# Part of an expert lookup moved from VectorE to GpSimd, between the gathers

### Which function is being tuned?

```python
s1 = einsum('thd,nd->thn', q[:, :, 0], key1); s2 = einsum('thd,nd->thn', q[:, :, 1], key2)
v1, i1 = top_k(s1, 16); v2, i2 = top_k(s2, 16)
cand_s = (v1[..., :, None] + v2[..., None, :]).reshape(T, 8, 256)
cand_i = (i1[..., :, None] * 128 + i2[..., None, :]).reshape(T, 8, 256)
best_s, pos = top_k(cand_s, 16)
expert = take_along_axis(cand_i, pos, axis=-1)
gate = softmax(best_s)
u = take(down, expert, axis=0)
act = gelu(einsum('thed,td->the', u, t))
out = einsum('the,thed->td', gate * act, take(up, expert, axis=0))
```

### What was edited?

In the prompt tiles the table of candidate expert numbers is built on GpSimd, ahead of gather 108 of the tile before. For heads 4 to 7 and ranks 8 to 15, VectorE still compares positions, now all at once and into buffers of their own; GpSimd multiplies by the table and sums by halving additions, in six steps ahead of gathers 114 to 119, and copies the numbers out ahead of gather 120. VectorE waits for the table before its first lookup, and the next tiles' use of the borrowed buffers waits for GpSimd. The sample tile stays as it was. Some semaphores are merged to make room.

```diff
@@ route_vector: where the table of candidate expert numbers was built
-            link(dve.tensor_scalar(f[:, :, 0, :], f[:, :, 0, :], 128.0, None, ALU.mult))
-            for dst, src in ((cand, v), (cidx, f)):
-                at = 0
-                slots.upto(55 if dst is cand else 56)
-                for a, n, b, w in CAND:
-                    ... one addition for each of the 14 entries of CAND
+            scaled = dve.tensor_scalar(f[:, :, 0, :], f[:, :, 0, :], 128.0, None, ALU.mult)
+            if t:
+                link.hold(scaled, index_in)
+            else:
+                link(scaled)
+            slots.upto(55)
+            last = pairs_of(dve, cand, v)
+            slots.upto(56)
+            if not t:
+                last = pairs_of(dve, cidx, f)
             link.hold(last, passed)
...
-            link(dve.tensor_copy(posf, pos))
+            if t:
+                link(dve.tensor_copy(posf, pos))
+                for n in range(2):
+                    shape = [P, 2, 8, NCAND]
+                    dve.tensor_tensor(low_ranks[n], iota[:, :].unsqueeze(1).unsqueeze(1).to_broadcast(shape),
+                                      posf[:, 4 + 2 * n:6 + 2 * n, 8:16].unsqueeze(3).to_broadcast(shape), ALU.is_equal)\
+                       .then_inc(ranks_in.sem, 1)
+                dve.wait_ge(index_ready.sem, index_ready.due(t - 1, 1))
+            else:
+                link(dve.tensor_copy(posf, pos))
...
+                if t and mark >= 65:
+                    continue
                 slots.upto(mark)
...
-            link.hold(dve.tensor_copy(expert[:, t % 2, :], expf.rearrange("p h k -> p (h k)")), handed)
+            found = expert[:, t % 2, :].rearrange("p (h k) -> p h k", k=TOPK)
+            if t:
+                slots.upto(66)
+                dve.tensor_copy(found[:, 0:4, :], expf[:, 0:4, :])
+                link.hold(dve.tensor_copy(found[:, 4:8, 0:8], expf[:, 4:8, 0:8]), handed)
+            else:
+                link.hold(dve.tensor_copy(found, expf), handed)
@@ on GpSimd, called before the gather of slot s while tile t - 1's rows are gathered
+INDEX_AT, SEARCH_AT = 108, 114
+            def search(pool, t, s):
+                link = Link(pool, pool_link, t - 1)
+                link.n = (s > INDEX_AT) + (0, 1, 2, 7, 8, 9, 14)[max(0, min(s - SEARCH_AT, 6))]
+                if s == INDEX_AT:
+                    pool.wait_ge(index_in.sem, index_in.due(t - 1, 1))
+                    link.hold(pairs_of(pool, cidx, halves(f16)), index_ready)
+                if SEARCH_AT <= s < SEARCH_AT + 6:
+                    n, step = divmod(s - SEARCH_AT, 3)
+                    h, at_rank = slice(4 + 2 * n, 6 + 2 * n), low_ranks[n]
+                    if step == 0:
+                        pool.wait_ge(ranks_in.sem, ranks_in.due(t - 1, n + 1))
+                        link(pool.tensor_tensor(at_rank, at_rank, cidx[:, h, :].unsqueeze(2)
+                                                .to_broadcast([P, 2, 8, NCAND]), ALU.mult))
+                    for left in ((), (50,), (25, 13, 7, 4))[step]:
+                        n_of, keep = left // 2, left - left // 2
+                        link(pool.tensor_tensor(at_rank[:, :, :, 0:n_of], at_rank[:, :, :, 0:n_of],
+                                                at_rank[:, :, :, keep:left], ALU.add))
+                    if step == 2:
+                        link(pool.tensor_tensor(expf[:, h, 8:16].unsqueeze(3), at_rank[:, :, :, 0:1],
+                                                at_rank[:, :, :, 1:2], ALU.add))
+                if s == SEARCH_AT + 6:
+                    found = expert[:, t % 2, :].rearrange("p (h k) -> p h k", k=TOPK)
+                    link.hold(pool.tensor_copy(found[:, 4:8, 8:16], expf[:, 4:8, 8:16]), pool_handed)
+                    link.close()
...
                         pool.wait_ge(used.sem, used.due(u, on.index(old) + 1 + credit)).then_inc(passed.sem, 1)
+                    if t < T:
+                        search(pool, t + 1, s)
                     pool.indirect_dma_start(rows[:, g % RING, :], None, A["experts"],
```

More of the change, by code:

```diff
@@ L53 @@
 DVE_LINKS_SAMPLE = 46
-ROUTE_LINKS = 41
+ROUTE_LINKS, ROUTE_LINKS_SAMPLE = 35, 41
 END_LINKS = 4
@@ L133, in prepare @@
         proj_done = signal("proj_done")
-        act_evac = signal("act_evac")
-        dve_evac = signal("dve_evac")
+        evacuated = signal("evacuated")
         zeroed = signal("zeroed")
@@ L176, in _ @@
                 sp.dma_start(dst, src).then_inc(later_loaded.sem, 16)
-            sp.wait_ge(act_evac.sem, 3)
-            sp.wait_ge(dve_evac.sem, 3)
+            sp.wait_ge(evacuated.sem, PGROUPS)
             sp.dma_start(out[P + SEQ:P + TOKENS, 0:P_RWKV], p_sample).then_inc(stored.sem, 16)
@@ L208, in _ @@
                     if evacuations(j - 2, 0):
-                        ins.then_inc(act_evac.sem, 1)
+                        ins.then_inc(evacuated.sem, 1)
         @block.vector
@@ L232, in _ @@
                     if evacuations(j - 2, 1):
-                        ins.then_inc(dve_evac.sem, 1)
+                        ins.then_inc(evacuated.sem, 1)
         @block.tensor
@@ L270 @@
 MARKS = 71
+INDEX_AT, SEARCH_AT = 108, 114
+POOL_LINKS = 16
 BEGIN, LAST, END = 6, 7, MARKS + 4
@@ L529, in mix_and_route @@
         i16 = i16f.bitcast(U32)
-        pos, posf, expf = (part(fac, 768 + n * 128, (8, TOPK)) for n in range(3))
-        pos = pos.bitcast(U32)
+        pos = part(fac, 768, (8, TOPK)).bitcast(U32)
+        low_ranks = [part(buf, 0, (2, 8, NCAND)) for buf in (p_cur, bk)]
+        posf, expf = (part(y, 256 + n * 128, (8, TOPK)) for n in range(2))
         gsum = part(fac, 1160, (2, 8))
@@ L543, in mix_and_route @@
         consts = flag("mix_consts")
-        copied = flag("copied")
+        out_stored = flag("out_stored")
         ones_ready = flag("ones_ready")
-        late_consts = flag("late_consts")
         tile_end = flag("mix_tile_end", 3, 4)
@@ L593, in mix_and_route @@
         s_loaded = flag("s_loaded")
-        s_stored = flag("s_stored")
         gn_var = flag("gn_var")
@@ L632, in mix_and_route @@
         sexp = flag("sexp")
-        route_link = flag("route_dve_link", ROUTE_LINKS)
-        passed = flag("dve_passed")
+        route_link = flag("route_dve_link", ROUTE_LINKS, ROUTE_LINKS_SAMPLE)
+        passed = flag("wait_passed")
+        index_in = flag("index_in")
+        index_ready = flag("index_ready")
+        ranks_in = flag("ranks_in", 2)
+        pool_handed = flag("pool_handed")
+        pool_link = flag("pool_link", POOL_LINKS)
         handed = flag("handed")
         row_in = [flag(f"row_in{r}", 16) for r in range(RING)]
-        row_free = flag("row_free")
         dotted = flag("dotted", SLOTS)
@@ L727, in mix_scalar @@
             slots.upto(7)
+            if t >= 2:
+                act.wait_ge(pool_handed.sem, pool_handed.due(t - 2, 1))
             for n, dst in enumerate((arT[:, :, 0:P], arT[:, :, P:2 * P], bT, kT)):
@@ L846, in mix_vector @@
             dve.wait_ge(exps_ready.sem, exps_ready.due(t, 4))
+            if t >= 2:
+                dve.wait_ge(pool_handed.sem, pool_handed.due(t - 2, 1))
             if sample:
@@ L1345, in route_tensor, with pairs_of @@
             scores(3)
+        def pairs_of(eng, dst, src):
+            at = 0
+            for a, n, b, w in CAND:
+                out = dst[:, :, at:at + n * w]
+                if n == 1:
+                    last = eng.tensor_tensor(out, src[:, :, 1, b:b + w],
+                                             src[:, :, 0, a:a + 1].to_broadcast([P, 8, w]), ALU.add)
+                else:
+                    last = eng.tensor_tensor(out, src[:, :, 0, a:a + n],
+                                             src[:, :, 1, b:b + 1].to_broadcast([P, 8, n]), ALU.add)
+                at += n * w
+            return last
+        halves = lambda x: x.rearrange("p (h s) k -> p h s k", s=2)
         def route_vector(dve, t, slots):
@@ L1385, in route_vector @@
             link(dve.tensor_copy(f16, i16))
-            halves = lambda x: x.rearrange("p (h s) k -> p h s k", s=2)
             v, f = halves(v16), halves(f16)
-            link(dve.tensor_scalar(f[:, :, 0, :], f[:, :, 0, :], 128.0, None, ALU.mult))
-            for dst, src in ((cand, v), (cidx, f)):
-                at = 0
-                slots.upto(55 if dst is cand else 56)
-                for a, n, b, w in CAND:
[L1393 to L1400, removed]
+            scaled = dve.tensor_scalar(f[:, :, 0, :], f[:, :, 0, :], 128.0, None, ALU.mult)
[8 more added lines that the diff above has]
+                last = pairs_of(dve, cidx, f)
             link.hold(last, passed)
@@ L1552, in _ @@
                 for dst, src in copies:
-                    sp.dma_start(dst, src).then_inc(copied.sem, 16)
+                    sp.dma_start(dst, src).then_inc(out_stored.sem, 16)
                 queries_sync(sp, 0, m, SEQ)
@@ L1558, in _ @@
```

(22 more changed lines are left out.)

### Where does the old version spend its time?

The page is one execution under the profiler, slowest core; times in us unless marked ns, Lnnn a source line. Parts: engine busy times, 40 slices in busy tenths (PEclk is TensorE's granted clock), DMA queues, the critical chain, the costliest instruction groups (busy, mean ns, idle before and its releaser), DMA issues.

```text
span 3837.1 us, 42718 instructions
## 1 busy us (share of the span) xinstructions
PE 2951.4 (77%) x13712; PEld 1731.3 (45%) x13712; DVE 2896.3 (75%) x5915; ACT 1221.1 (32%) x3831; POOL 1539.6 (40%) x1323
## 2 busy tenths in 40 slices
PE   7999978778767886787778876877787778776546
PEld 4655636444543554354526452635263536352112
DVE  2221548789969886988798879887978799789785
ACT  2212132424322432343233323332424243323223
POOL 1333124334433443344334433543334334435544
PEclk9999988898889888988888889978978889888769
DMA  8324469999999999999999999999999999999998
GB/s 269 104 94 160 144 244 410 417 425 369 399 425 408 377 383 425 408 380 408 425 403 371 396 425 390 376 426 422 381 366 412 420 374 397 426 425 382 427 427 373
DMA packets 239124, 1409.31 MB, mean 367 GB/s; under 512 B 27427, under 2 KB 52771, under 8 KB 91430
## 3 DMA queue, kind: packets, MB, share of 16 engines
q0 software_dynamic: 170784, 1223.91, 77.3%
q1 hardware_dynamic: 57046, 164.97, 11.2%
q10 hardware_dynamic: 11072, 17.70, 1.3%
HBM read 1373.56 MB, written 34.17 MB: 367 GB/s over the span
## 4 chain that ended last, share of the span: by engine, by line
DVE 31%; PE 23%; DMA 20%; issue 7%; ACT 3%; POOL 2%; DVEq 0%; POOLq 0%; PEldq 0%
DMA ex_rows<-experts,mx_expert 19%; DVE ex_rows L1683 12%; PE mx_ps L1669 9%; DVE mx_acc L1693 5%; POOL ex_rows L1628 2%; DMA mx_ex<-w_out 2%; PE mx_ps L1076 2%; PE mx_ps L1083 2%; PE mx_ps L1040 1%; PE mx_ps L1079 1%; DVE mx_pqb L1434 1%; DVE mx_fac L1435 1%; PE mx_ps L1312 1%; DVE mx_pqb L1432 1%; PE mx_ps L1186 1%
## 5 line engine op out<-in xcount | busy, mean ns | idle before, releaser
L1628 POOL DMA_INDIRECT ex_rows<-experts,mx_expert x1152 | 1408.1, 1222 | 1919.6 <-PE mx_ps L1669 996.9
L1669 PE MATMUL mx_ps<-ex_rows,ex_diag 128*128 128x512 f32 x2572 | 1388.6, 682 | 440.9 <-ACT ex_diag L1649 433.3
L1683 DVE CUSTOM_DVE_ANT_0 ex_rows<-ex_rows,mx_acc 128x1024 f32<-128x1024 f32 x1152 | 1378.7, 1223 | 363.2 <-DMA ex_rows<-experts,mx_expert 342.0
L1669 PEld LDWEIGHTS mx_ps<-ex_rows,ex_diag 128*128 128x128 f32 x2572 | 517.3, 216 | 1160.1 <-issue 1153.1
L1639 ACT ACTIVATE ex_coef<-ex_coef 128x1 f32<-128x1 f32 x1152 | 223.3, 201 | 1924.4 <-DVE ex_coef L1683 1922.8
L1693 DVE SCALAR_TENSOR_TENSOR mx_acc<-ex_rows,ex_coef,mx_acc 128x1024 f32<-128x1024 f32 x509 | 653.4, 1284 | 25.8 <-ACT ex_coef L1642 11.8
L1492 PE MATMUL mx_ps<-pj_w,pj_hT 128*128 128x432 f32 x768 | 293.9, 541 | 5.5 <-ACT mx_acc L1505 4.7
L1642 ACT ACTIVATE ex_coef<-ex_coef,mx_gate 128x1 f32<-128x1 f32 x1152 | 282.5, 284 | 10.8
L1649 ACT ACTIVATE ex_diag<-cn_ident,ex_coef 128x128 f32<-128x128 f32 x643 | 242.5, 394 | 10.3
L1492 PEld LDWEIGHTS mx_ps<-pj_w,pj_hT 128*128 128x128 f32 x768 | 147.3, 195 | 138.6 <-issue 135.9
L1532 POOL TENSOR_TENSOR st_split<-mx_acc 128x432 f32<-128x432 f32 (+1 forms) x40 | 40.5, 1013 | 260.4 <-ACT mx_acc L1505 222.6
(11 more groups left out here) (321 smaller groups left out, 3706.4 us busy)
## 6 DMA issues: line engine op xcount, KB each, us to landing
mx_fac<-w_q SPq DMA_DIRECT2D x46, 512.0 KB, 12.8
mx_ex<-w_out SPq DMA_DIRECT2D x36, 512.0 KB, 9.7
mx_ex<-w_q SPq DMA_DIRECT2D x36, 512.0 KB, 19.0
ex_rows<-experts,mx_expert POOLq DMA_INDIRECT x1152, 14.7
proj_rows<-mx_acc ACTq DMA_DIRECT2D x48, 216.0 KB, 1.9
mx_p_cur<-w_q SPq DMA_DIRECT2D x19, 512.0 KB, 15.1
mx_xs<-w_q SPq DMA_DIRECT2D x19, 512.0 KB, 17.0
mx_fac<-w_out SPq DMA_DIRECT2D x18, 512.0 KB, 15.2
```

Source lines behind the costliest of these rows:

```text
L1628: pool.indirect_dma_start(rows[:, g % RING, :], None, A["experts"], bass.IndirectOffsetOnAxis(expert[:, t % 2, s:s + 1], 0))\
L1669: last = pe.matmul(bank(6 + c), diag[:, diags.due(t, n) % DIAGS, :], up[:, r, c * 512:(c + 1) * 512], start=n == 0, stop=n == len(on_pe(t) ...
L1683: dve.tensor_tensor_reduce(out=down[:, r, :], in0=down[:, r, :], in1=tn[:, :], scale=1.0, scalar=0.0, op0=ALU.mult, op1=ALU.add, accum_out ...
```

### What were the times without the change?

| | |
|---|---|
| median of 3 runs | 3831.85 us (3828.9 to 3833.67) |
| the profiled execution | 3838.85 us, its span 3837.1 us |
| VectorE busy | 2896.3 us, 75% of the span |
| TensorE busy | 2951.4 us, 77% |
| GpSimd busy | 1539.6 us, 40% |
| ScalarE busy | 1221.1 us, 32% |
| gathers (software DMA queue) | 1223.91 MB, 77.3% of 16 engines' span |
| DMA over the span | 1409.31 MB, mean 367 GB/s |

### What happened to the run time?

Change in run time: +0.76%.

The changed kernel took 3861.82 us (median of 4 runs, 3857.15 to 3866.7), the kernel before 3832.76 us in the same sessions: a ratio of 1.0076, 95% interval 1.006 to 1.0092. It is slower by 29 us. The profiled execution has a span of 3857.1 us.

A forecast was written before the change was run, and what follows sets the result against it. VectorE was taken to bound the top-k stretch, gathers mostly the rest. Of 6.4 us spared per tile (51 us over eight), GpSimd delays and waits for rows left 3, 24 us in all: 3808 us, range 3782 to 3842.

The forecast's parts named there:

- VectorE sets the pace in the top-k stretch: Near each prompt tile's end VectorE, busy 13.26 and 13.72 of 14 us, was said to bound; about 8 us transfer lost.
- 3 of 6.4 us per tile: Net gain kept per prompt tile after GpSimd's delays and VectorE's added waits for rows; 24 us in all.
- VectorE loses 6.4 us per tile: In the top-k stretch, index-table additions (2.4 us) and four heads' multiplications and reductions (4.0 us) leave VectorE; 51 us over eight tiles.
- the rival: GpSimd's slow pieces hold back gathers 108 to 120 by 6 us or more per tile; about 3855 us; chance of slower 0.16.
- GpSimd's work is some 10 us per tile: Multiplication 1.9 us, halving additions about as much again, table 2 to 4 us, in pieces of 1 to 4 us before gathers.
- Five or six gathers under way hide most of the delays: Gathers land 14.7 us after issue, about 2.5 us transfer each; only the starved part loses 1 to 2 us per tile.

### Why the time went up, and where the prediction failed

The kernel got 29 us slower. The main cause is that GpSimd's share of the lookup stands in the queue that issues the gathers. Per tile it puts 14 us of work between seven consecutive gathers; buffers are free, but the gathers come too seldom, and with the lookup alone on GpSimd the transfer falls to 249 GB/s over 14 us. With that work replaced by 13 us of memsets, which leave VectorE undisturbed, the kernel took 1.0035 of the time before; with nothing in its place 0.9955. The difference, 0.80 points or 31 us (the two intervals leave about 10 us either way), is the price of holding the gathers, and it shows as VectorE waiting 386.2 us for rows instead of 343.0. The second cause is that GpSimd's tensor instructions stop VectorE's: with the real lookup the ratio is 1.007, another 0.35 points or 13 us (give or take 12), and VectorE's busy time is 43 us longer than with the memsets. These 13 us are what the stretching adds to gathers that are already held back, not its price by itself: with the real lookup VectorE waits only 350.3 us for rows, so its longer instructions largely take the place of waits for rows. No run stretched VectorE's instructions with the gathers free. Against both stands what VectorE is relieved of, worth 17 us. With the table on GpSimd too, as in the change, the ratio is 1.0076.

Point by point:

- *VectorE sets the pace in the top-k stretch, and less work there shortens the tile.* Right. With 32 us less on VectorE and only two waits and a copy per tile put on GpSimd the kernel took 3818.3 us against 3836.3, so about half of what VectorE is spared reaches the end. The forecast kept 3 of 6.4 us per tile, nearly the same share, but that was meant to be net of GpSimd's delays; that the shares agree is luck.
- *VectorE loses 6.4 us per tile.* Right in instructions, wrong in time. VectorE was busy 2896.3 us before and 2900.0 us after, because its instructions were stretched: the 800-element comparison from 988 to 1714 ns, single dot products from 1.22 to 2.75 us. The forecast had no term for this; it appears only in the rival, as GpSimd being slow beside VectorE, while it is VectorE that pays.
- *GpSimd's work is some 10 us per tile.* Mis-sized by half. The 1.01 us that the estimate starts from is the mean of two forms; the 432-column addition alone took 1.13 us. The 800-element multiplication was estimated at 1.9 us and took 2.07 and 2.41 us, the table at 2 to 4 us and took 6.6 us, the lookup as a whole took 14.1 us: 20.7 us together. Most of the error is in the halving additions, estimated at about 4 us per tile and measured at 9.3: with 192, 96, 48 and 32 columns they took 0.24 to 1.42 us each, hardly by their size. That some of them stood behind VectorE in their turn is argued, not shown.
- *Five or six gathers under way hide most of the delays; 1 to 2 us per tile come off.* This is the step that failed. It holds for a single stop: with only a wait put ahead of gather 108, 14.3 us without a gather in the tile looked at, the kernel took 1.0008 of the time before (0.9989 to 1.0027), since the next gathers go out every 1.2 to 1.7 us and refill the queue. 4.7 us of memsets spread over six places showed no cost either, though a price in proportion to that of 13 us would be 11 us, about what the intervals leave. But 13 us spread over seven gathers leave one every 3.3 us (seven in 23 us), and a gather is transferred in 2.5 us, so the queue only shrinks; it had also been drawn down by the wait of 9 us for the comparisons just before, though the runs don't price that part. The price was 3.9 us per tile (31 us over eight), where the forecast took off 1 to 2.
- *The rival: the pieces hold back the gathers by 6 us or more and VectorE waits for the table, about 3855 us.* Its first half and its time came true (3861.8 us). Its second didn't: it was GpSimd that waited for VectorE, 13.2 us per tile, and that wait by itself showed no cost. The time of the rival came from the held gathers and the stretched instructions together, so that its closeness is in part luck.

On the stretched instructions the Trainium skill has a rule, in "SBUF — State Buffer", under "Who interferes with whom": a VectorE instruction with two SBUF inputs contends with a GpSimd instruction that reads SBUF, not with one that only writes it, and the shared ports are an exclusive lock, so that the order of issue decides who is blocked. The trace agrees for VectorE: the comparison, the multiplication and the dot product, with two inputs, grew by up to 1.53 us; the reduction, with one, stayed at 986 ns; and beside 400 memsets per tile the comparison took 987 ns. For GpSimd it agrees less exactly: its multiplication that began at 3102.09 us, with a VectorE comparison running until 3102.91, took 2.41 us, only 0.34 more than the other one's 2.07.

Four things stay open. Why moving the table four gathers later took back about 12 of the 29 us was not isolated. The 13 us given to VectorE's stretching are a difference of two ratios of about that uncertainty; that VectorE's busy time grew by 43 us is certain, how much of it reaches the end is not. The kernels without the real lookup gather other rows than the right ones for a quarter of the slots; that this doesn't change the time was assumed. And TensorE's granted clock, averaged over the span, was 0.861 in the changed kernel against 0.876 in the kernel before, whose own runs lie between 3822.8 us at 0.880 and 3848.0 us at 0.869: whether the lower clock is a part of the 29 us or follows from them no run separates. The 31 us don't hang on it, as the clock was 0.868 with the lookup left out and 0.866 with the 400 memsets.

### What carries over to other kernels?

An engine that issues the transfers is not idle because it waits: what is put into its queue is paid in transfers when, over a longer stretch, the issues come further apart than one transfer takes (here 3.3 us against 2.5). Before moving elementwise work from VectorE to GpSimd, count it against both: the work's length between issues, and the time for which VectorE's two-input instructions will stand still beside it. A single stop may be free where pieces are not: 20 us in one place, wait and table together, showed no cost here where no pieces followed. Whether this lookup would be free in one place, where the queue is full, was not tried. Size short GpSimd instructions by measured short ones, not by their element count.

### What did the runs show of the hardware?

- A VectorE instruction of two inputs that starts while a GpSimd tensor instruction runs ends late by nearly what is left of it (1.53 us late, 1.67 us left): 2.75 us instead of 1.22, 2.52 instead of 0.99. Over the run, with the lookup alone on GpSimd, this was 45 us for 110 us of its instructions.
- GpSimd's times beside a busy VectorE don't follow the size: additions of 16 elements took 722 ns in the mean in one group and 282 ns in another, and those of 96 columns 1275 ns, longer than the 919 ns of 400 columns.
- GpSimd's one-column memsets go out every 0.033 us (128 in 4.18 us) while each is shown as 161 to 186 ns long in the mean, and VectorE's instructions beside them keep their length.
- A stop of 14 us in the gathers, once per tile, is not seen in the time (ratio 1.0008, 0.9989 to 1.0027) when the issuing engine can then catch up at 1.2 us per gather.
